# A residual turned for the next matmul in units of two feature tiles: a scaled identity, scalings on two engines, and a norm applied later

**Profiler page.** How to read it: one execution, slowest core, us unless ns; L and a number is a source line. 1 busy time by engine, 2 the same in 40 slices (tenths; PEclk the granted TensorE clock), 3 DMA queues, 4 the chain that set the end, 5 groups by cost and what they waited for, 6 DMA issues and landing times.

```text
span 1339.6 us, 16194 instructions
## 1 busy us (share of the span) xinstructions
PE 1302.0 (97%) x6503; PEld 1070.1 (80%) x6503; DVE 930.4 (69%) x1029; ACT 661.5 (49%) x928; POOL 28.3 (2%) x56
## 2 busy tenths in 40 slices
PE   8998998999999999999999999999999999999998
PEld 8986676888887788887788887787888887788887
DVE  5368888776658776677876667966766786744444
ACT  5355765645456444445544445753344566644442
POOL 2200010000000000000000000000000000000000
PEclk9999998999999999999999999999999999999999
DMA  8996668777775787874678784587778632455551
GB/s 252 259 364 193 189 236 322 273 286 278 274 290 205 260 293 280 281 279 147 240 262 281 281 311 163 183 300 278 257 279 280 224 126 97 156 188 188 189 188 63
DMA packets 162762, 317.98 MB, mean 237 GB/s; under 512 B 7128, under 2 KB 108944, under 8 KB 153472
## 3 DMA queue, kind: packets, MB, share of 16 engines
q1 hardware_dynamic: 158800, 305.44, 65.9%
q0 software_dynamic: 3712, 11.45, 3.2%
q10 hardware_dynamic: 176, 0.05, 0.0%
HBM read 314.56 MB, written 1.84 MB: 236 GB/s over the span
## 4 chain that ended last, share of the span: by engine, by line
PE 87%; DVE 8%; ACT 3%; issue 1%; DMA 1%; SPq 0%; ACTq 0%; DVEq 0%
PE bank L736 27%; PE bank L738 26%; PE bank L737 26%; PE bank L847 2%; DVE full L1978 2%; DVE wlo L1869 1%; DVE xt L1966 1%; DVE mix L1964 1%; ACT whi L1390 1%; DMA raw<-in_w_in 1%; PE bank L773 1%; PE bank L797 0%; PE bank L1105 0%; DVE mix L1978 0%; DMA xt<-in_x 0%
## 5 line engine op out<-in xcount | busy, mean ns | idle before, releaser
L1869 DVE TENSOR_TENSOR wlo<-raw,whi 128x2048 fp32r<-128x2048 f32 x202 | 462.5, 2291 | 222.3 <-ACT whi L1390 222.1
L1390 ACT ACTIVATE whi<-raw 128x2048 fp32r<-128x2048 f32 x205 | 392.2, 1914 | 179.1 <-PE bank L738 169.2
L736 PE MATMUL bank<-whi,uhi 128*128 128x512 f32 (+2 forms) x1168 | 454.9, 389 | 11.3 <-DVE ulo L1991 7.4
L738 PE MATMUL bank<-whi,ulo 128*128 128x512 f32 (+2 forms) x1168 | 446.3, 382 | 0.0
L737 PE MATMUL bank<-wlo,uhi 128*128 128x512 f32 (+2 forms) x1168 | 445.4, 381 | 0.0
L736 PEld LDWEIGHTS bank<-whi,uhi 128*128 128x128 f32 x1168 | 220.7, 189 | 58.4 <-issue 17.4
L738 PEld LDWEIGHTS bank<-whi,ulo 128*128 128x128 f32 x1168 | 220.6, 189 | 43.2
L737 PEld LDWEIGHTS bank<-wlo,uhi 128*128 128x128 f32 x1168 | 221.0, 189 | 40.0 <-issue 0.5
L736 PE MATMUL bank<-whi,hsplit 128*128 128x512 f32 (+1 forms) x512 | 198.0, 387 | 0.0
L738 PE MATMUL bank<-whi,hsplit 128*128 128x512 f32 (+1 forms) x512 | 195.9, 383 | 0.0
L737 PE MATMUL bank<-wlo,hsplit 128*128 128x512 f32 (+1 forms) x512 | 195.8, 382 | 0.0
(11 more groups left out here) (269 smaller groups left out, 928.8 us busy)
## 6 DMA issues: line engine op xcount, KB each, us to landing
raw<-in_ffn_w_in SPq DMA_DIRECT2D x176, 512.0 KB, 4.7
ada<-in_ada_w SPq DMA_DIRECT2D x72, 1024.0 KB, 7.5
raw<-in_ffn_w_out SPq DMA_DIRECT2D x44, 1024.0 KB, 5.0
raw<-in_w_in SPq DMA_DIRECT2D x16, 1024.0 KB, 8.1
raw<-in_w_mlp_in SPq DMA_DIRECT2D x16, 1024.0 KB, 6.8
raw<-in_w_mlp_out SPq DMA_DIRECT2D x16, 1024.0 KB, 4.8
ada<-in_kv_ada_w SPq DMA_DIRECT2D x8, 1024.0 KB, 7.5
raw<-in_w_kv SPq DMA_DIRECT2D x8, 1024.0 KB, 5.1
```

The costliest lines, as they stand in the source:

```text
L736: nc.tensor.matmul(o, sh, mh, start=start, stop=False, skip_group_check=skip)
L738: return nc.tensor.matmul(o, sl, mh, start=False, stop=stop, skip_group_check=skip)
L1390: ins = nc.scalar.activation(whi[:, ring(n), :], raw[:, ring(n), :], ACT.Copy)
L1869: ins = nc.vector.tensor_tensor(wlo[:, ring(n), :], raw[:, ring(n), :], whi[:, ring(n), :].bitcast(F32), ALU.subtract)
```

**Starting point.**

| what | value |
|---|---|
| median of 3 runs | 1342.3 us (1341.03 to 1342.6) |
| the profiled execution: its time, its span | 1341.63 us, 1339.6 us |
| TensorE busy, VectorE, ScalarE | 1302.0 us (97%), 930.4 us (69%), 661.5 us (49%) |
| chain that ended last, by engine | PE 87%, DVE 8%, ACT 3%, issue 1%, DMA 1% |
| chain, VectorE lines | `full` L1978 2%, `wlo` L1869 1%, `xt` L1966 1%, `mix` L1964 1% |
| granted TensorE clock, whole run | 0.995 of full; 0.81 in 222 to 240 us (change 1), 1.00 in the stretches of changes 2, 4, 5, 6 and 7 |
| one modulation job on VectorE (L1856) | 2345 ns; the half of one (L1899) 0.88 and 0.94 us on the chain |
| split of one slot: ScalarE `whi`, VectorE `wlo` | 1914 ns, 2291 ns |

**Reference program.**

```python
h = h + rms_norm(y @ w_out, norm_mix_post)                 # change of stage 1
u = rms_norm(h, norm_mlp_pre)                              # no shift, no modulation: the "plain" one
f = square(relu(u @ w_mlp_in)) @ w_mlp_out                 # "mlp", 1024 -> 4096 -> 1024
h = h + rms_norm(f, norm_mlp_post)                         # change of stage 2
# second block: modulated norms; mods = silu(c) @ ada_w + ada_b
h = modulate(rms_norm_2(x, norm_g), shift, scale)          # x*rsqrt(mean(x*x)+eps)*g*(1+scale)+shift
x = x + 0.5 * (1 + g) * swiglu(h, ffn_w_in, ffn_w_out)     # ffn0 .. ffn3, 1024 -> 2816 -> 1024
# between them a pooling mixer, keys and values (kv), queries (wq) with attention
```

**Modification.**

- The work at a change of stage goes in eight units of two feature tiles and 128 tokens, in place of four of four tiles. `first_chunk` begins with the first unit and transposes later ones between its matmuls.
- Token tile 0: the residual isn't scaled by ScalarE and then transposed; ScalarE scales a 128x128 identity by the row factors, and a matmul of the residual with it turns and scales in one. Token tile 1 is scaled as before.
- `full` of even units is made by ScalarE, of odd units by VectorE (before: all by VectorE).
- Change 1: the raw residual is transposed, and the norm's row factor is applied later, as the scale of the relu. The mean squares are taken after the first units.
- The first step of the mean (`+ eps`) is taken as soon as the first half is there.
- Fillers (`keep_busy`) are dealt anew, several sums of modulations move from windows into slots or the other way, and five modulation jobs move from the first attention (`between_pairs`) into mlp.

```diff
-PAIR_JOBS = [next(_jobs) for _ in range(5)]
...
-    for _m in list(range(2, 32, 2)) + [31]:
+    _odd = [5, 9, 13, 17, 21, 31] if _n == "mlp" else [31]
+    for _m in sorted(list(range(2, 32, 2)) + _odd):
...
-                        ((1, 1), (((0, 1), "turn", 7, 0), (2, 0, 4, 0), (2, 1, 5, 0), (3, 0, 6, 0))),
-                        (("mlp", 3), ((3, 1, 7, 0),)),
-                        ((2, 0), ((4, 0, 6, 0), (4, 1, 7, 0))),
-                        ((2, 1), ((5, 0, 4, 0), (5, 1, 5, 0))),
+                        (("mlp", 3), (((0, 1), "turn", 7, 0),)),
+                        (("mlp", 10), ((2, 0, 7, 0),)),
+                        (("mlp", 12), ((2, 1, 7, 0),)),
+                        (("mlp", 14), ((3, 0, 7, 0),)),
+                        (("mlp", 16), ((3, 1, 7, 0),)),
+                        ((2, 0), ((5, 0, 4, 0), (5, 1, 5, 0), (4, 0, 6, 0), (4, 1, 7, 0))),
                         (("ffn0", 3), (((6, 7), "sum", 7, 0),)),
                         (("ffn0", 5), (((6, 7), "turn", 7, 0),)),
-                        ((3, 0), (((18, 19), "sum", 7, 0),)),
-                        ((3, 1), (((18, 19), "turn", 7, 0),)),
-                        ((4, 0), ((8, 0, 4, 0),)),
-                        ((4, 1), ((8, 1, 5, 0),)),
+                        (("ffn0", 20), (((18, 19), "sum", 7, 0),)),
+                        (("ffn0", 22), (((18, 19), "turn", 7, 0),)),
+                        ((4, 0), ((8, 0, 7, 0),)),
+                        ((4, 1), ((8, 1, 6, 0),)),
                         (("ffn1", 3), ((17, 0, 7, 0),)),
                         (("ffn1", 5), ((17, 1, 7, 0),)),
-                        ((5, 0), (((9, 10), "sum", 7, 0),)),
-                        ((5, 1), (((9, 10), "turn", 7, 0),)),
-                        (("ffn2", 4), ((11, 0, 7, 0),)),
-                        (("ffn2", 6), ((11, 1, 7, 0),)),
-                        (("ffn2", 8), (((12,), "sum", 7, 0),)),
-                        (("ffn2", 10), (((12,), "turn", 7, 0),)),
-                        ((6, 0), ((13, None, 7, 0), ((15, 16), "sum", 6, 0))),
-                        ((6, 1), (((15, 16), "turn", 6, 0), (14, 0, 4, 0), (14, 1, 5, 0)))):
+                        (("ffn1", 20), (((9, 10), "sum", 7, 0),)),
+                        (("ffn1", 22), (((9, 10), "turn", 7, 0),)),
+                        ((5, 0), ((11, 0, 7, 0), (11, 1, 6, 0))),
+                        (("ffn2", 4), (((12,), "sum", 7, 0),)),
+                        (("ffn2", 6), (((12,), "turn", 7, 0),)),
+                        (("ffn2", 20), (((13,), "sum", 7, 0),)),
+                        (("ffn2", 22), (((13,), "turn", 7, 0),)),
+                        ((6, 0), ((14, 0, 4, 0), (14, 1, 5, 0))),
+                        ((6, 1), (((15, 16), "sum", 6, 0),)),
+                        (("wq", 2), (((15, 16), "turn", 7, 0),))):
...
+        UNITS = [(t, 4 * c + 2 * h) for c in range(2) for t in range(2) for h in range(2)]
+        def unit_bank(e, i):
+            t, k = UNITS[i]
+            if e == 5:
+                return bank[k // 2][:, t * T:(t + 1) * T]
+            even0, even, odd = (4, 6, 5) if e == 1 else (0, 3, 2)
+            return bank[odd if i % 2 else even if i else even0][:, 0:T]
+        def unit_u(buf, i):
+            t, k = UNITS[i]
+            return buf[:, k:k + 2, t * P:(t + 1) * P]
...
-            def turn_u(e, t):
-                for c in range(2):
-                    pe.wait_ge(u0_ready, 4 * turned(e) + 2 * t + c + 1)
-                    for k in range(4):
-                        ins = nc.tensor.transpose(bank[2 * t + c][:, k * P:(k + 1) * P],
-                                                  xs_of(e)[:, t, 512 * c + k * P:512 * c + (k + 1) * P], ident)
-                    ins.then_inc(u_turned, 1)
+            def turn_unit(e, i):
+                t, kk = UNITS[i]
+                c = kk // 4
+                if e == 1:
+                    pe.wait_ge(x_ready, 2 * t + c + 1)
+                elif t == 0:
+                    pe.wait_ge(u0_ready, SCALED[e] + 1)
+                    if i < 2:
+                        pe.wait_ge(x_ready, 4 * (e - 1) + 2 + i)
+                else:
+                    pe.wait_ge(u0_ready, SCALED[e] + 2 + c)
+                for k in range(2):
+                    to, s = unit_bank(e, i)[:, k * P:(k + 1) * P], slice((kk + k) * P, (kk + k + 1) * P)
+                    if e == 1:
+                        ins = nc.tensor.transpose(to, xt[:, t, s], ident)
+                    elif t == 0:
+                        ins = nc.tensor.matmul(to, xt[:, 0, s], mix_t[:, 0, 0:P], start=True, stop=True)
+                    else:
+                        ins = nc.tensor.transpose(to, mix_t[:, t, s], ident)
+                ins.then_inc(u_turned, 1)
             def keep_busy(count, o):
                 for _ in range(count):
                     nc.tensor.transpose(o[:, 0:P], ident, ident)
+            BUSY = {1: (0, 8), 2: (0, 0), 4: (0, 4), 5: (0, 0), 6: (0, 0), 7: (8, 4)}
             def first_chunk(n, e, o):
+                before_turn, behind = BUSY[e]
+                spare = bank[{1: 6, 4: 5, 5: 3, 7: 1}.get(e, 6)]
+                def part(t, q, k):
+                    return u_part(o[t][:], n + q, 4 * q + k, k, t, q == 0 and k == 0, q == 1 and k == 3)
                 window(e, 0)
-                if e == 2:
-                    keep_busy(18, bank[5])
-                turn_u(e, 0)
+                keep_busy(before_turn, spare)
+                turn_unit(e, 0)
+                turn_unit(e, 1)
                 window(e, 1)
-                if e == 4:
-                    pe.wait_ge(x_ready, 16)
-                    keep_busy(8, bank[3])
-                if e in (5, 7):
-                    keep_busy(10 if e == 5 else 14, bank[3 if e == 7 else 6])
-                for t in range(2):
-                    for q in range(2):
-                        pe.wait_ge(lo_done, n + q + 1)
-                        pe.wait_ge(u_lo, 4 * e + 2 * t + q + 1)
-                        for k in range(4):
-                            ins = u_part(o[t][:], n + q, 4 * q + k, k, t, q == 0 and k == 0, q == 1 and k == 3)
-                        if t == 1:
-                            ins.then_inc(pe_done, 1)
-                        if t == 0 and q == 0:
-                            turn_u(e, 1)
+                keep_busy(behind, spare)
+                first = TURNS[e] + 1
+                pe.wait_ge(lo_done, n + 1)
+                pe.wait_ge(u_lo, first)
+                part(0, 0, 0)
+                part(0, 0, 1)
+                pe.wait_ge(u_lo, first + 1)
+                part(0, 0, 2)
+                turn_unit(e, 2)
+                turn_unit(e, 3)
+                part(0, 0, 3)
+                pe.wait_ge(u_lo, first + 2)
+                part(1, 0, 0)
+                part(1, 0, 1)
+                turn_unit(e, 4)
+                pe.wait_ge(u_lo, first + 3)
+                part(1, 0, 2)
+                turn_unit(e, 5)
+                part(1, 0, 3).then_inc(pe_done, 1)
+                pe.wait_ge(lo_done, n + 2)
+                pe.wait_ge(u_lo, first + 4)
+                part(0, 1, 0)
+                part(0, 1, 1)
+                turn_unit(e, 6)
+                pe.wait_ge(u_lo, first + 5)
+                part(0, 1, 2)
+                turn_unit(e, 7)
+                part(0, 1, 3)
+                pe.wait_ge(u_lo, first + 6)
+                part(1, 1, 0)
+                part(1, 1, 1)
+                pe.wait_ge(u_lo, first + 7)
+                part(1, 1, 2)
+                part(1, 1, 3).then_inc(pe_done, 1)
...
-            def norm(v, t, parts=(0, 1)):
-                for c in parts:
-                    if v:
-                        act.wait_ge(x_ready, 4 * (v - 1) + 2 * t + c + 1)
-                    link(square(half_of(xt, t, c), half_of(xs_of(v), t, c), t, c))
-                if 1 not in parts:
-                    return
-                link(root(t, 0))
-                for c in range(2):
-                    nc.scalar.activation(half_of(xs_of(v), t, c), half_of(xt, t, c), ACT.Copy,
-                                         scale=cell(t, 3)).then_inc(u0_ready, 1)
...
+            def full_unit(e, i, g, shift):
+                act.wait_ge(u_turned, TURNS[e] + i + 1)
+                t, kk = UNITS[i]
+                for k in range(2):
+                    o, at = unit_bank(e, i)[:, k * P:(k + 1) * P], slice(kk + k, kk + k + 1)
+                    to = full[:, kk + k, t * P:(t + 1) * P]
+                    if shift is None:
+                        ins = nc.scalar.activation(to, o, ACT.Copy, scale=g[:, at])
+                    else:
+                        ins = nc.scalar.activation(to, o, ACT.Identity, bias=shift[:, at], scale=g[:, at])
+                link(ins)
+            def high_unit(e, i):
+                if i % 2:
+                    act.wait_ge(u_made, MADE[e] + i // 2 + 1)
+                nc.scalar.activation(unit_u(uhi, i), unit_u(full, i), ACT.Copy).then_inc(u_hi, 1)
+            def scaled(c):
```

(242 more changed lines are left out.)

32 lines of the change are left out of this document (6 added, 26 removed).

**Estimate beforehand.** TensorE was taken to bound nearly everywhere, waiting at stage changes for a VectorE and ScalarE chain; 13 + 4.5 + 5.5 + 3.5 - 6 = 20.5 us less, so 1322 us, between 1312 and 1333.

**After the run.** New time over old: 1.0104, so slower.

The changed kernel took 1356.09 us (median of 4 runs, 1354.64 to 1358.01) against 1342.01 us before: ratio 1.0104, 95% interval 1.0089 to 1.0118. It is 14 us slower; 20 us less had been forecast. The profiled executions took 1354.64 and 1341.63 us.

The account below looks back on a forecast made before the run.

Parts of the forecast that it names:

- the allowance for the second token tile: At a change of stage: ScalarE gets busier, and the second token tile may stall the matmuls for up to 1 us.
- The 3 to 3.5 us counted as gain per change: Changes 4, 5, 6 and 7: units of two tiles and a scaled identity save 3 to 3.5 us each, together 13.
- the 4.5 us for change 2: Change 2: 4.5 us less, since VectorE also delays the next slot there before the change.
- The gain ahead of the first matmul: Change 6: 4.5 us from start of transposes to first matmul become some 2 us with units of two tiles.
- The identity: Ahead of the transposes at a change of stage: a scaled identity saves about 0.5 us.
- Change 1 came out as counted: Change 1: without norm and scaling ahead, first matmul near 228 in place of 234.49 us; VectorE's adds pace it; 5.5 us less.
- The first attention, right in kind: First attention: five jobs, 11.7 us of VectorE, leave it; only partly on the chain, so 3.5 us less.
- The moved sums, about right: mlp, ffn0, ffn1 and ffn2: sums of modulations now run in slots where TensorE is full; 6 us more.
- The strongest way to the other side: Fewer fillers lower the clock at several changes, five moved jobs hold up mlp's weight transfers; some 25 us, giving 1347 us.

**Why the prediction was wrong.**

**Main cause.** The kernel is slower because at five changes of stage TensorE waits inside the first two slots of the new stage. A slot is 1 MB of weights, 24 matmuls at these places. From the first matmul of the stage to the 49th, 12.4 us passed before and 17.0 to 17.2 after (changes 4 to 7), 4.6 to 4.8 us more each, while the first of them came only 1.4 to 3.1 us earlier after the last old one. With these five changes alone turned as before, and all else as changed, the kernel took 1338.95 us against 1356.09, and 1342.01 before the change.

**How the 4.6 us come about.** A unit is two feature tiles of one token tile, counted from 0 to 7; it is turned by TensorE, scaled by ScalarE or VectorE, rounded by ScalarE, and its rest is taken by VectorE, and only then used.

In change 6 TensorE waits 0.90, 0.55, 0.45 and 1.24 us (0.26 us before in the same two slots); by the starts of the matmuls the idle times are 1.06, 0.72, 0.62 and 1.40, 3.8 us, against 0.4 before. Three are waits for a unit that isn't ready. From the turn of unit 2 to its use pass 2.2 us (1084.36 to 1086.54), and only three matmuls, 0.7 us, stand between; before, a token tile was turned with twelve matmuls still to run. Units 4 and 6 have six matmuls between, but take 3.0 and 2.5 us (1088.04 to 1091.03, 1092.49 to 1094.94), since VectorE's queue has the scaling of the next odd unit ahead of their rest: unit 5 is turned at 1089.18 and scaled from 1089.82 (0.73 us), and the rest of unit 4 starts only at 1090.46.

The fourth wait is a matter of order on ScalarE: the split of the third slot's weights (into a high and a low part) stood behind the last unit, while ScalarE had idled 1.91 us ahead of unit 6. Turning units 4 to 7 earlier alone gave 1350.31 us, the split ahead of unit 6 alone 1349.46, both 1343.04: 13 of the 14 us by order alone, with the same work, though some 1.7 us of these are a higher granted clock in change 2, as far as one profiled execution each can tell.

Unit 2 can't be helped by an earlier turn: its scaled residual is ready only at 1084.06 us, 0.3 us ahead of the turn, and its wait stayed (0.89 us) in both kernels with earlier turns; no run moved ScalarE's work ahead of it. The rest of the 4.6 us, some 1.2 us, is turning in five pieces in place of one (1.4 us against 0.8) and the first step behind each piece or wait, 0.31 to 0.34 us to the next matmul in place of 0.23 (eight times, before twice).

**The step that failed** is the allowance for the second token tile: the prediction said that ScalarE gets busier and that the tile "may stall the matmuls for up to 1 us", and took the end of the change as its start moved forward. It summed the path to the first new matmul and didn't follow units 2 to 7 and the third slot's weights through the queues. The stall was named but entered the sum at nothing: 4.5 us less 2, and 0.5 for the identity, are 3 us already without it. In its place the two slots became 4.6 to 4.8 us longer in changes 4 to 7, and 4.9 in change 2. The 3 to 3.5 us counted as gain per change became a loss of 1.4 to 3.4, and the 4.5 us for change 2 a loss of 2.6; together 17.5 us gained by the forecast and 12.9 us lost by the timelines, which is all of the miss but a few us.

**The gain ahead of the first matmul was also too large.** The prediction counted 3 to 3.5 us a change; measured were 1.6, 1.4, 3.1 and 2.1 us in changes 4 to 7, since it took change 6, with the longest wait of the four (7.56 us against 5.04, 5.87 and 5.72), for all. The path from the turns to the first matmul came to 2.5 us in change 6 (1079.69 to 1082.19), where some 2 were said and 4.5 measured before.

**Two engines for the scalings, a scaled identity.** The identity was said to save 0.5 us ahead of the turns. Put back to a scaled residual, the kernel took 1354.27 us, which can't be told from 1356.09. It helped only where nothing stood ahead of the turns (0.9 us in changes 2 and 7), and cost some 0.4 us inside the two slots. The Trainium skill, "Perfetto Trace Analysis", section "Optimizing Scalar/DVE Operations", says: "If Scalar/Vector aren't saturated, but are causing bubbles on other engines, breaking up instructions may allow work to be completed sooner." The trace agrees for the first unit, and disagrees for the whole: with the pieces queued so close to their use, the waits inside the two slots of change 6 grew from 0.4 to 3.8 us.

**Change 1 came out as counted, in part by luck.** At this change the residual is turned raw, and the norm is applied later. It took 18.28 us in place of 23.38, 5.1 us less where 5.5 were counted. The wait for the first matmul fell from 11.14 to 3.47 us, more than thought, and 2.6 us were given back in the two slots. But no run took this part back alone, and the norm isn't the only thing that went. In the kernel before, these lines stand at change 1:

```profile
228.49 1.97 PE L797 MATMUL bank<-cst,mix 128*128 128x128 f32 x8 [3.75 <-ACT mix L1427]
...
231.10 3.95 PE L773 MATMUL bank<-acc,cst 128*128 128x512 f32 x6
231.10 1.47 DVE L1991 TENSOR_TENSOR ulo<-full,uhi 128x512 fp32r<-128x512 f32 x2
```

The first rest was taken by about 231.8 us (the first of the two), yet the first matmul started at 234.49, behind six pieces of modulation sums in TensorE's queue. These moved into mlp, where their price was counted apart. TensorE worked from 228.49 to 234.49 without a pause, and its granted clock was 0.61 of full over 228 to 235 us, which makes up to 2.7 us by an estimate (0.39 of 7 us); in the changed kernel the clock is 1.00 over 219 to 236.

**The first attention, right in kind.** 3.5 us were counted; from a matmul just ahead of the attention (116.26 and 115.12 us) to change 1 the timelines have 107.09 us before and 104.70 after, 2.4 us less. The other 1.1 us of the 3.5 ahead of change 1 lie ahead of the attention, where the granted clock before was 0.87 over 100 to 113 us (1.00 after) and where the start also shifts by some us from execution to execution of the same instructions (change 1's last old matmul started at 219.82, 221.10 and 224.27 us in three kernels that don't differ up to there). **The moved sums, about right:** 6 us were counted; mlp, ffn0 with pool, and ffn1 are 3.1, 0.2 and 1.8 us longer, 5.1 us together; before, the clock was lowered shortly ahead of change 4 (0.57 over 626 to 630 us, TensorE busy throughout; some 1.7 us), so the sums there cost nearer 2 us than 0.2 (kv with ffn2, 1.3 us longer, went back to its former 223.3 us with the turns put back, so its sums cost nothing). And no transfer held up mlp, where TensorE was busy in all of 239 to 412 us.

What makes wq with wo 2.3 us longer was not taken apart: with the turns put back it is 0.8, with both edits of order 2.0.

**The strongest way to the other side was named wrongly.** It was said to be the clock and the weight transfers. Of the changes, the clock of the changed kernel fell in change 2 alone: its mean was 0.72 of full over these 6 us, 419 to 425, with matmuls of 512 columns 0.43 us apart in place of 0.23, so some 1.7 us (0.28 of 6). At change 1, where it was low before, it stayed full.

**What to carry to other kernels.**

When a chain that hides behind matmuls is cut into smaller units, follow each unit to its use, not only the first: a unit has to be started as many matmuls ahead as its own latency is long (here, for unit 2, 2.2 us against 0.7 us of cover), and the order in the engines' queues sets that latency: what stands ahead of its scaling or its rest counts too (here the next unit, 3.0 us in all). Look in the same stretch for work of the stage behind (here a 1.9 us split) that is queued after the last unit while its engine idles ahead of it. An experiment that moves only the place of instructions tells waits by order from waits by load.

**What the runs showed of the hardware.**

The granted clock in change 2 differed between two kernels whose instructions are the same up to that place: over 419 to 425 us it was 0.72 in the changed kernel and in the one with earlier turns, and 1.00 in the one with the early split and in the one with both, each with one execution profiled. TensorE had waited 0.46 and 1.47 us just ahead in the changed kernel, where the clock fell, and 0.46 and 1.48 us in the one with the early split, where it stayed: these waits alone don't decide it. The lower of the two levels, 1.2 GHz, shows in the starts of the first matmuls of the changed kernel:

```profile
419.70 0.76 PE L749 MATMUL bank<-whi,uhi 128*128 128x512 f32 x1 [1.47 <-DVE ulo L2082]
420.27 0.63 PE L750 MATMUL bank<-wlo,uhi 128*128 128x512 f32 x1
420.69 0.63 PE L751 MATMUL bank<-whi,ulo 128*128 128x512 f32 x1
```

The Trainium skill, "TensorE: Matmul & The Clock Gate", section "Wait — 56ns, not 53.3ns?", gives 426.7 ns from start to start for 512 columns at the lower clock; the trace agrees (0.42 to 0.43 us from 420.27 to 422.40). For the full clock the same section gives 215.7 ns; these runs show 0.227 to 0.23 us, with a weight load for each matmul.
